# Hybrid decoder layer on 8 cores: who issues the small first loads and the maximum's write, and in which order the last tile's work stands

### Which function is being tuned?

```python
mod = silu(c) @ w_ada + b_ada                      # sh1, sc1, ga1, sh2, sc2, ga2
hn = rmsnorm(x, g_pre1) * (1 + sc1) + sh1
q, k, v, o, ig, fg, u = split(hn @ w_in)           # 4*512 + 8 + 512 columns
h = rmsnorm(mlstm(q, k, v, logsigmoid(fg), ig), g_head) * sigmoid(o)
p = pool_mixer(u, w_pool) * pool_scale             # trailing means minus the token
x = x + ga1 * rmsnorm(concat(h, p) @ w_out, g_post1)
f = square(relu((rmsnorm(x, g_pre2) * (1 + sc2) + sh2) @ w_up)) @ w_down
x = x + ga2 * rmsnorm(f, g_post2)
```

### What was edited?

Three things are changed. (1) The small loads of the start (`call`, the biases and norm weights of modulation parts 1 and 0, the gate weights and gate biases) are issued by ScalarE, and `xs`, `wp`, `pscol`, `ghcol`, `sgb`, `n0` by GpSimd; SyncE issues only the large pieces there. (2) `bounce` is split: ScalarE writes the maximum to DRAM right after it has made it (`max_out`), SyncE reads it back (`max_in`); tile 0's read comes after all pieces of `w_in`. (3) Tile 7's u is projected in slot 6 before o rather than at its end, its window sums and pooled rows come in slot 6 (the pooled rows get a place of their own, `mixP7`); ScalarE casts the first `w_up` block; and the order of the last slot is anew on TensorE, ScalarE and VectorE. Some waits at the start are moved to later points of the same engine.

```diff
-UPHOME = (2, 3, 0, 1, 4)
-UPFREE = (("v", 7, 1), ("o", 7, 1), ("qk", 7, 1), ("qk", 7, 3), ("u", 7, 1))
+UPHOME = (2, 4, 3, 0, 1)
+UPFREE = (("v", 7, 1), ("u", 7, 1), ("o", 7, 1), ("qk", 7, 1), ("qk", 7, 3))
...
+    mixP7 = sb("mixP7", [128, 4, T], BF16, over=offs["bg"])
+    poolT = lambda i: mixP7 if i == NT - 1 else mixT[i % 2][:, 4:8, :]
...
@@ TensorE, slot i and the last slot
+            if i == 6:
+                fm2("u", 7, 0, 4); fm2("u", 7, 1, 4)
             tm("o", i + 1, 0, 3); tm("o", i + 1, 1, 3)
...
-            fm2("u", i + 1, 0, 4); fm2("u", i + 1, 1, 4)
+            if i < 6:
+                fm2("u", i + 1, 0, 4); fm2("u", i + 1, 1, 4)
...
         readout(7, 1)
         wo(6, 1)
+        s_mix()
         hT_T(9)
         hh(7, 0)
         up(0, 6, T)
         hh(7, 1)
+        s_wo()
         last_n()
         e.wait_ge(*at("upc", 2, 0)); e.wait_ge(*at("upc", 2, 1))
         up(0, 8, T)
+        s_sum(1)
+        wo(7, 0)
         up(0, 10, T)
-        s_mix()
-        wo(7, 0)
-        s_wo()
+        wo(7, 1)
         e.wait_ge(*at("upc", 3, 0)); e.wait_ge(*at("upc", 3, 1))
         up(0, 12, T)
-        s_sum(1)
-        wo(7, 1)
         up(0, 14, T)
...
@@ ScalarE
+        def max_out(i):
+            e.wait_ge(*at("decay", i))
+            if i >= 2:
+                e.wait_ge(*at("mub", i - 2, 0)); e.wait_ge(*at("mub", i - 2, 1))
+            for w in range(2):
+                e.dma_start(out=muscr[i % 2, :, w].rearrange("j h t -> h j t"),
+                            in_=MA[i % 2][:, w, :].rearrange("h (j t) -> h j t", j=2)).then_inc(*dsig("mus", "mus_", i, w))
...
         e.activation(out=sil[:, :], in_=sil[:, :], func=AF.Exp, scale=-1.0).then_inc(*sig("act", "sil", 2))
+        bias(1); bias(0)
+        e.dma_start(out=gst[:, :, :], in_=w_in[:, 2048:2056].rearrange("(k p) n -> p k n", p=128)).then_inc(*dsig("gst", "gst"))
+        e.dma_start(out=gb[0:4, :], in_=b_ig.rearrange("(h o) -> h o", o=1)).then_inc(*dsig("gbi", "gbi"))
+        e.dma_start(out=gb[32:36, :], in_=b_fg.rearrange("(h o) -> h o", o=1)).then_inc(*dsig("gbf", "gbf"))
         row_sums(0)
...
         decay(0)
+        max_out(0)
...
@@ VectorE, last slot
         masked(7, 0); masked(7, 1)
+        post("wo", 5, 1)
...
-        post("wo", 5, 1)
-        pooled(7)
+        s_readout()
+        state(7, 0)
+        head_sums(7, 0)
         for ev in (("pooled", 7), ("qa", 7, 1), ("wts", 7, 1), ("aL", 7, 1)):
             e.wait_ge(*at(*ev))
         square(0, 0, T)
+        head_rows(7, 0)
+        post("wo", 6, 0)
+        square(0, 2, T)
+        s_rows()
         scale_rows(9, 0); scale_rows(9, 1)
-        post("wo", 6, 0)
-        state(7, 0)
-        head_sums(7, 0)
-        head_rows(7, 0)
-        square(0, 2, T); square(0, 4, T)
...
@@ GpSimd, slot 6
-            if i == 6:
-                cast_up(0, 0); cast_up(0, 1)
...
-            if i == 6:
-                cast_up(1, 0); cast_up(1, 1)
+            if i == 6:
+                window_sums(7)
             scaled_q(i + 1, 0); scaled_q(i + 1, 1)
             mask(i + 1, 0); mask(i + 1, 1)
-        window_sums(7)
+        cast_up(1, 0); cast_up(1, 1)
...
@@ SyncE
         for k in range(6, 8):
             ada_first(k)
-        bias(1); bias(0)
-        e.dma_start(out=gst[:, :, :], ...
...
-            if name == "q":
-                bounce(0)
+        max_in(0)
         load_x(2)
```

More of the change, by code:

```diff
@@ L198, in program @@
     h4 = lambda ap: ap.rearrange("p (h c) -> p h c", h=4)
-    PACE = {"g": (0.9, 6.0), "gt": (0.1, 2.0), "v": (1.75, 1.5), "o": (1.75, 1.5), "qk": (1.75, 1.5), "u": (1.75, 1.5), "st": (0.25, 3.0),
-            "kt": (0.25, 4.0), "ro": (1.0, 6.0), "wo": (3.5, 5.0), "hh": (0.25, 5.0), "hT": (0.5, 6.0), "up": (1.8, 1.3), "dn": (14.0, 4.0)}
+    PACE = {"s_wo": (1.4, 8.0), "g": (0.9, 6.0), "gt": (0.1, 2.0), "v": (1.75, 1.5), "o": (1.75, 1.5), "qk": (1.75, 1.5), "u": (1.75, 1.5), "st": (0.25, 3.0),
+            "kt": (0.25, 4.0), "ro": (1.0, 6.0), "wo": (3.5, 5.0), "hh": (0.25, 5.0), "hT": (0.5, 6.0), "up": (1.8, 3.0), "dn": (14.0, 4.0)}
     def take(e, *group, n=1, b=None):
@@ L270, in down_free @@
             e.wait_ge(*at(*ev))
-    tail = lambda i: ("qk", 0, 3) if i == 0 else ("u", i, 1)
+    tail = lambda i: ("qk", i, 3) if i in (0, NT - 1) else ("u", i, 1)
     hTm = lambda t: hTb if t % 2 else hT
@@ L367, in wo @@
                 for k in range(8):
-                    ins = e.matmul(pv[:, half * 512:(half + 1) * 512], lhsT=mixT[i % 2][:, k, j * 128:(j + 1) * 128],
+                    src = mixT[i % 2][:, k, :] if k < 4 else poolT(i)[:, k - 4, :]
+                    ins = e.matmul(pv[:, half * 512:(half + 1) * 512], lhsT=src[:, j * 128:(j + 1) * 128],
                                    rhs=w_out_t[:, k, half * 512:(half + 1) * 512], start=(k == 0), stop=(k == 7))
@@ L534, in tensor_program @@
         fm2("u", 0, 0, 4); fm2("u", 0, 1, 4)
+        s_sum(0)
         win_cast(e, "v")
@@ L537, in tensor_program @@
         gt(0)
+        s_hT(0)
         win_cast(e, "o")
@@ L621, in tensor_program @@
         readout(7, 0)
+        clock["banks"] = 8
         up(0, 2, T)
@@ L881, in cast_out, with cast_up @@
             G.found[("used", "wout", p)] = G.found[("woutc", p)]
+        def cast_up(blk, half):
+            up_free(e, blk)
+            e.wait_ge(*at("upp", blk, half))
+            e.activation(out=wup[blk][:, 4 * half:4 * half + 4, :], in_=staged(("upp", blk, half), 4), func=AF.Copy).then_inc(*sig("act", "upc", blk, half))
         def spread_copy(kind, dst):
@@ L896, in s_squares, with bias @@
             e.activation(out=sA[:, :], in_=src, func=AF.Square, accum_out=sst[:, 0:1]).then_inc(*sig("act", "s_ss", which))
+        def bias(kind):
+            for g in range(4):
+                c = g * 256
+                e.dma_start(out=bg[32 * g:32 * g + 32, kind % 2, 0, :], in_=b_ada[kind * D + c:kind * D + c + 256].partition_broadcast(32)).then_inc(*dsig("bg%d" % (kind % 2), "bgp", kind, g, 0))
+                if kind in GNAME:
+                    e.dma_start(out=bg[32 * g:32 * g + 32, kind % 2, 1, :], in_=gvec[GNAME[kind]][c:c + 256].partition_broadcast(32)).then_inc(*dsig("bg%d" % (kind % 2), "bgp", kind, g, 1))
+            G.found[("bg", kind)] = G.found[("bgp", kind, 3, 1 if kind in GNAME else 0)]
+        def max_out(i):
[5 more added lines that the diff above has]
+                            in_=MA[i % 2][:, w, :].rearrange("h (j t) -> h j t", j=2)).then_inc(*dsig("mus", "mus_", i, w))
+            G.found[("mus", i)] = G.found[("mus_", i, 1)]
+        e.wait_ge(*at("call0"))
+        e.dma_start(out=call[0:NM, :], in_=c_all[:, :]).then_inc(*dsig("call", "call"))
         e.wait_ge(*at("call"))
@@ L912, in scalar_program @@
         forget(0)
+        e.wait_ge(*at("xs"))
+        s_squares(0, xs[:, :])
         cast_win("v", 1)
         u_evac(0, 0); u_evac(0, 1)
+        s_root(0)
         decay(0)
+        max_out(0)
         cast_win("o", 0)
@@ L955, in scalar_program @@
                 out_sums("wo", i - 1, 0)
+            if i == 6:
+                u_evac(7, 0); u_evac(7, 1)
             o_evac(i + 1, 0)
@@ L959, in scalar_program @@
             o_evac(i + 1, 1)
+            max_out(i + 1)
             head_squares(i, 1)
@@ L962, in scalar_program @@
             head_scale(i, 1)
+            if i == 6:
+                cast_up(0, 0)
             columns(i + 1)
@@ L971, in scalar_program @@
             hh_evac(i, 0)
-            u_evac(i + 1, 0); u_evac(i + 1, 1)
+            if i < 6:
+                u_evac(i + 1, 0); u_evac(i + 1, 1)
             hT_half(i + 2, 0)
+            if i == 6:
+                cast_up(0, 1)
             if i == 0:
@@ L991, in scalar_program @@
                 ins.then_inc(*sig("act", "vblk"))
-        row_sums(9)
         relu(0, 0, T)
         gate(7)
+        head_squares(7, 0)
         out_sums("wo", 6, 0)
-        head_squares(7, 0)
         state_copy(7, 0)
@@ L1001, in scalar_program @@
         head_scale(7, 0)
+        e.wait_ge(*at("s_den"))
+        small(("s_hln",), sc[:, 15:16], sc[:, 14:15], AF.Ln, scale=1.0 / 128)
+        e.activation(out=sc[:, 16:17], in_=sc[:, 15:16], func=AF.Exp, scale=-0.5).then_inc(*sig("act", "s_hrs"))
         relu(0, 4, T)
+        row_sums(9)
         head_squares(7, 1)
@@ L1006, in scalar_program @@
         out_sums("wo", 6, 1)
+        evac(("s_mT",), mixTs[:, :, :].rearrange("p k m -> p (k m)"), bank16("s_mT")[:, 0:256])
         hh_evac(7, 0)
@@ L1010, in scalar_program @@
         hh_evac(7, 1)
+        e.wait_ge(*at("full", "s_wo"))
+        s_squares(1, bank("s_wo")[:, 0:256])
         evac(("nT",), kws[0:4, :], bank("nT")[0:4, 0:128])
         relu(0, 8, T)
-        e.wait_ge(*at("s_den"))
-        small(("s_hln",), sc[:, 15:16], sc[:, 14:15], AF.Ln, scale=1.0 / 128)
-        e.activation(out=sc[:, 16:17], in_=sc[:, 15:16], func=AF.Exp, scale=-0.5).then_inc(*sig("act", "s_hrs"))
+        s_root(1)
+        out_sums("wo", 7, 0)
```

(91 more changed lines are left out.)

15 lines of the change are left out of this document (3 added, 12 removed).

### Where does the old version spend its time?

The page is one execution under the profiler, slowest core; times in us unless marked ns, Lnnn a source line. Parts: engine busy times, 40 slices in busy tenths (PEclk is TensorE's granted clock), DMA queues, the critical chain, the costliest instruction groups (busy, mean ns, idle before and its releaser), DMA issues.

```text
span 885.8 us, 17784 instructions; the slowest of 8 cores (871.4 to 885.8 us)
## 1 busy us (share of the span) xinstructions
PE 772.7 (87%) x6169; PEld 533.3 (60%) x6212; DVE 391.3 (44%) x717; ACT 363.5 (41%) x777; POOL 227.6 (26%) x204
## 2 busy tenths in 40 slices
PE   2274989889889999846999999999999999999995
PEld 1142564646556566524888887568477585674862
DVE  1041434385544746566851045234353362643611
ACT  2143768567467766523330144233323233141311
POOL 3100430335143453834555240020110110101101
PEclk9568899999899999969999999999999999999998
DMA  8898759734874779974899633002022041120201
GB/s 250 246 307 263 223 189 283 266 89 74 267 267 157 253 248 280 304 237 137 254 294 307 235 118 122 1 24 75 24 85 84 24 132 37 66 79 24 72 1 48
DMA packets 83477, 142.79 MB, mean 161 GB/s; under 512 B 7002, under 2 KB 50718, under 8 KB 82350
## 3 DMA queue, kind: packets, MB, share of 16 engines
q1 hardware_dynamic: 83390, 141.65, 50.3%
HBM read 120.17 MB, written 21.92 MB: 160 GB/s over the span
## 4 chain that ended last, share of the span: by engine, by line
PE 71%; DMA 9%; DVE 8%; issue 5%; ACT 3%; SPq 3%; POOL 1%; DVEq 0%; ACTq 0%; POOLq 0%
PE ps L598 23%; PE ps L698 19%; PE ps L305 7%; PE ps L670 6%; PE ps L368 4%; PE ps L311 3%; DMA muscr<-MA 2%; DMA stg<-w_up 2%; DMA stg<-w_ada 2%; DMA stg<-w_in 1%; PE ps L286 1%; DMA stg<-w_out 1%; PE ps L384 1%; PE ps L421 1%; DVE mixT L1231 1%
## 5 line engine op out<-in xcount | busy, mean ns | idle before, releaser
L698 PE MATMUL ps<-wdn,fT 128*128 128x512 bf16 x750 | 165.6, 379 | 1.1 <-issue 0.2
L717 ACT ACTIVATE rl<-ps 128x512 f32<-128x512 f32 (+1 forms) x136 | 75.1, 553 | 133.1 <-PE ps L598 97.0
L698 PEld LDWEIGHTS ps<-wdn,fT 128*128 128x128 bf16 x768 | 75.1, 98 | 89.2 <-issue 0.2
L598 PE MATMUL ps<-hT,wup 128*128 128x256 bf16 (+1 forms) x1024 | 119.1, 278 | 3.5 <-DVE ST L1184 2.3
L1498 POOL TENSOR_TENSOR stg<-stg,ftmp 128x1024 f32<-128x1024 f32 x15 | 35.7, 2384 | 335.7 <-DVE ftmp L1140 335.7
L1362 DVE TENSOR_TENSOR fT<-rl 128x512 bf16<-128x512 f32 x104 | 85.5, 836 | 67.2 <-ACT rl L717 67.2
L598 PE MATMUL ps<-hTb,wup 128*128 128x256 bf16 x1024 | 113.5, 273 | 0.1
L598 PEld LDWEIGHTS ps<-hT,wup 128*128 128x128 bf16 x1024 | 100.4, 99 | 21.0 <-issue 4.5
L1140 DVE SCALAR_TENSOR_TENSOR ftmp<-ps,stat,GA 128x1024 f32<-128x1024 f32 x31 | 39.7, 1282 | 153.9 <-ACT stat L764 153.9
L598 PEld LDWEIGHTS ps<-hTb,wup 128*128 128x128 bf16 x1024 | 100.0, 98 | 12.6 <-issue 0.2
L305 PE MATMUL ps<-hT,w_in_t 128*128 128x256 bf16 x768 | 91.8, 281 | 10.8 <-ACT w_in_t L727 9.9
(11 more groups left out here) (249 smaller groups left out, 917.8 us busy)
## 6 DMA issues: line engine op xcount, KB each, us to landing
stg<-w_ada SPq DMA_DIRECT2D x24, 1024.0 KB, 10.6
stg<-w_up SPq DMA_DIRECT2D x16, 1024.0 KB, 8.2
stg<-w_down SPq DMA_DIRECT2D x16, 1024.0 KB, 8.2
stg<-w_in SPq DMA_DIRECT2D x10, 1024.0 KB, 15.5
xn<-x_p SPq DMA_DIRECT2D x16, 512.0 KB, 10.9
mub<-muscr SPq DMA_DIRECT2D x16, 512.0 KB, 6.7
xq<-x_p SPq DMA_DIRECT2D x16, 512.0 KB, 7.2
x1scr<-xq SPq DMA_DIRECT2D x16, 512.0 KB, 4.6
```

What stands on the lines that cost most here:

```text
L598: ins = e.matmul(bk[:, h * T:h * T + n], lhsT=wup[(m + h) // 4][:, k, (m + h) % 4 * 128:((m + h) % 4 + 1) * 128], rhs=hTm(t)[:, k, 0:n], s ...
L698: ins = e.matmul(pv[:, half * 512:(half + 1) * 512], lhsT=fT[0][:, k, j * 128:(j + 1) * 128], rhs=wdn[:, k, half * 512:(half + 1) * 512], ...
L717: e.activation(out=out, in_=src, func=func, **kws_).then_inc(*sig("act", "read", *group))
```

### How long did it take before?

| | before |
|---|---|
| median of 3 runs | 886.82 us |
| profiled execution, its own time | 887.34 us |
| its span, on the slowest core | 885.8 us |
| PE busy | 772.7 us, 87% |
| DVE busy | 391.3 us, 44% |
| ACT busy | 363.5 us, 41% |
| POOL busy | 227.6 us, 26% |
| DMA moved | 142.79 MB, mean 161 GB/s |

### What did the forecast say?

The prediction took TensorE's waits at the start, paced by the loads of w_ada and w_in, and in the last tile's slot as the bound. Sum: 887 - 7 - 9 + 1 = 872 us, range 861 to 883 us.

### Did it help?

The edit saved 1.4% of the run time.

The kernel takes 874.21 us after the change (median of 4 runs, 872.6 to 878.08), against 887.89 us before (4 runs, 886.44 to 895.73): a ratio of 0.9857, with a 95% interval of 0.9821 to 0.9892, or 13 us.

A forecast was written before the change was run, and what follows sets the result against it.

The forecast's parts named there:

- The stretch behind them, for which 1 us was added: After 430 us nothing is removed; w_down's loads may bind for a microsecond or two; 1 us added.
- The start gives 7 us, and it is carried along: At the start, large loads following one another on SyncE's queue would gain 7 us, carried along through TensorE-filled slots.
- The last slot gives 9 us, half of two waits: Last tile's slot: of 18.2 us of TensorE's waits (13.7 and 4.5 us), about half, 9 us, would be gained.
- The pooled rows still cost VectorE their time, but in a slot with room: Tile 7's pooled rows, 8.56 us on the chain, moved to slot 6, would still take VectorE's time, but with room.
- The rival named in the prediction: Start: ScalarE's issues delay first rows and casts 10 us; slot 6 holds up tile 7; 891 us; slower: 0.07.

The follow-up runs named there:

- the last tile's part alone: The kernel before with everything of (3) in the change and nothing of (1) and (2): 872.19 us, ratio 0.9812.
- the start's part alone: The kernel before with (1) and (2) of the change, the last slot as before: 893.33 us, ratio 1.0043.

### Why was the prediction right on the sum and wrong on its terms?

**The main cause.** The 13 us come from the last tile's work, in slots 6 and 7. With the last tile's part alone the kernel took 872.19 us, a ratio of 0.9812, against 0.9857 for the whole change; with the start's part alone the ratio was 1.0043. On the slowest core the stretch from slot 5's modulation transposes to the first down-projection fell from 152.9 to 138.3 us. Inside it TensorE's idle time fell by 13.1 us (26.9 to 13.8), and its busy time by 1.4 us (125.9 to 124.5). The granted clock goes with that last amount: from 365 to 390 us it was 0.70 of full speed before, and 0.50, the lower of its two levels (1.2 and 2.4 GHz), in the last 10 us of these, where TensorE was idle for most of the 13.7 us wait; after, it was 0.93 from 365 to 390 us. That the clock accounts for the whole 1.4 us is not shown.

Of how this comes about, two things are shown. VectorE's pooled rows of the last tile and the window sums that they need were taken out of the last slot, and VectorE, ScalarE and TensorE have another order there; each of the two alone gives a part (below).

**Luck in the sum.** 872 us was forecast and 874.21 measured, but from terms that are wrong in opposite directions: the start gave nothing at slot 5 where 7 us were forecast, and the last slots gave 14.6 us where 9 were. The stretch behind them, for which 1 us was added, grew by 0.4 us.

**"The start gives 7 us, and it is carried along": this step failed, twice.** The prediction took the idle share of the DMA engines in two stretches, 3.9 and 3.8 us, as room that the large pieces would fill, and expected the slots behind to pass the gain on. Those two holes did shrink, and ScalarE began to cast the last `w_in` piece 5.3 us sooner, at 83.3 us. But first, the prediction did not ask what SyncE's first instruction had been holding back. That wait and the load of `call` stood ahead of the `w_ada` pieces; with `call` moved to ScalarE the pieces went out first, and `call` reached ScalarE at 20.96 us in place of 8.06. The silu, and TensorE's first products, came 13 us later, and SyncE stood 25.5 us for the staging buffers that those products free. So a new hole opened, a DMA share of 0.59 from 26 to 34 us where it was 1.00. With `call` issued by SyncE first again, and nothing else undone, ScalarE had it at 7.73 us, the last `w_in` cast began at 79.1 us, and the cores passed slot 5's modulation transposes 4.5 us sooner (median). Second, the lead was not carried along. Tile 1's gates began 4.4 us sooner than before, the write of its maximum 1.6 us sooner; that write took 6.7 us (4.4 before), and behind it in SyncE's order the third `w_out` piece was issued at 118.7 us, against 117.9 before. At slot 5 the kernel after stood 0.4 us ahead on the slowest core, and level in the median.

With the start's part alone the kernel became 4 us slower, and its traces put the loss in slots 6 and 7: 156.5 us in the median for a stretch that took 149.2. ScalarE's write of tile 7's maximum, behind the work on both halves of `o` in its order, was issued at least 27.1 us after slot 5's modulation transposes, and SyncE's at 19.5 us; TensorE then waited 3.3 to 8.9 us ahead of the first up-projection rows, where it had waited 3.1 us at most. The prediction counted the write's move off SyncE's queue as a gain only.

**"The last slot gives 9 us, half of two waits": right place, too small.** The stretch of slots 6 and 7 gave 14.6 us on the slowest core and 10.7 us in the median over the cores. TensorE's wait of 13.7 us for the readout fell to 3.8 us, the one of 4.5 us for the sample's rows went, and the one for the sample's normed rows grew from 0.7 to 4.4 us. That other waits would take the place of the old was forecast; that they would take half was too much.

**"The pooled rows still cost VectorE their time, but in a slot with room": wrong.** The four instructions that make the last tile's pooled rows cost 8.56 us in the last slot and 1.4 us in slot 6. They were long because GpSimd was casting `w_up` and adding rows beside them. With those casts held back until the pooled rows were made, and nothing else changed, they took about 0.42 us each and not 2.0 to 2.6. But that kernel was only 0.3% faster, since the casts then fell on VectorE's next instructions: two rows of `hn` took 5.12 us, for 1.41. So what paid was not the shorter instruction alone. With what lies in slot 6 alone (early u, sums and pooled rows, two casts by ScalarE, GpSimd's casts behind its masks) the ratio was 0.9892; with the new order of the last slot alone, pooled rows still in it and still 8.5 us long, it was 0.9944. In the median over the cores the stretch of slots 6 and 7 fell by 6.6 us, by 2.6 us, and by 11.9 us with both.

**The rival named in the prediction** had ScalarE's issuing of the small loads delay the first rows and casts. Its issues took 7.3 us in all (24.71 to 32.01 us), and the first rows began at 32.1 us after and 28.6 us before, 3.5 us later and not 10. With `call` first the issues ended at 27.7 us, and the first rows still began at 31.7 us, when their own load of `x` had landed: neither the issuing nor the late `call` held them up by much. In slot 6 the added casts and the early u did not hold up the kernel: with that half alone it was 1.1% faster.

**What stays open.** The whole change reached 874.21 us and the last tile's part alone 872.19 us, timed apart; the ratios 0.9857 and 0.9812 overlap in their intervals. That the start's part costs something is shown by it alone (1.0043, interval above 1); that the late write of the maximum is the cause is read from traces, and no run moved that write alone. With `call` first the whole change took 872.02 us, no less than the last tile's part alone. The split of slot 6's share between the earlier rows, ScalarE's casts and GpSimd's casts behind the masks was not tried. The run with the new order alone also opened an eighth PSUM bank to the up-projection, and TensorE waited 6.8 us for that bank.

### What carries over to other kernels?

Before a small load is moved to another engine's queue, see what its old place held back: ahead of six megabytes the first load here came at 8 us, beside them at 21 us, and whatever frees the first buffers waited with it. Before a step is given to an engine with a list of its own, see what stands ahead of it in that list: here a write came 7.6 us later or more. An instruction five times longer than its twin elsewhere in the trace may be waiting inside: look at what the neighbour engine does in those microseconds, and move one of the two to a stretch where the other is idle, since to shift it by a few microseconds mostly handed the wait on here. Idle DMA time is room only for loads whose buffers are free by then.

### What did the hardware show that I had not expected?

VectorE's pooled rows (128x256, both operands in SBUF) took 2.00 to 2.57 us beside GpSimd's casts and additions and 0.41 us without. The square of 128x512, also with both in SBUF, took 2.31 and 0.69 us, and two rows of `hn`, scaled from one float32 operand in SBUF, 5.12 and 1.41 us. An instruction with one operand in PSUM did not change: `ftmp`, 128x1024, took 1.27 to 1.29 us in all its 31 executions, beside GpSimd or not. The Trainium skill, page "SBUF — State Buffer", section "SBUF: two separate sides", says that VectorE and GpSimd share a pair of ports, and that whichever starts first holds it for its whole instruction, for a VectorE instruction with two SBUF inputs against a GpSimd one that reads SBUF, or for one in a two-port mode. The trace agrees: four of VectorE's instructions ended one by one with four of GpSimd's, at 371.5, 373.6, 376.1 and 378.1 us against two casts until 373.3, an addition until 375.8 and a cast until 377.8.

A load of 68 KB, issued at 2.08 us on ScalarE's queue while 6 MB went out on SyncE's, reached its reader at 20.96 us, and at 21.60 us with the start's part alone; issued first, on SyncE's queue, it came at 7.7 to 8.1 us. A queue of its own did not give it a way of its own. Loads of 32 KB that ScalarE issued from 24.7 us on landed in a median of 2.8 to 3.0 us, but the DMA engines' share was 0.59 from 26 to 34 us. With `call` first, the same loads, issued from 11.5 us on, took 8.3 to 8.9 us in the median, and one of 32 KB 23.0 us; the DMA engines' share was 0.99 from 10 to 20 us. That speaks against ScalarE's queue as such and for what ran beside it; `call` on ScalarE's queue with no pieces beside it was not tried. The Trainium skill, page "DMA: Bandwidth & Descriptors", section "Queues, rings and completion order", says that each DMA engine takes turns between queues, a packet at a time. No run here shows the turns, and none shows why the first load still waited 19 us.
